# One tensor for own rows and kept sums in a decoder step on eight cores: own rows, chunk buffers and page fetches moved

## The diff under test

The change does these things:

- The core's own rows (high and low part), the two small places for mixed sums and `x_high` become one tensor, so that one access pattern reaches from the own rows to the sums kept in `x_high`. In the second sweep one product of 264 columns and one of 132 columns stand where two of 132 and two of 66 stood. The first sweep has the same two products as before, at other addresses.
- The own rows are laid out in groups of three slices, 256 columns for each part. Copying them takes eight instructions instead of four, and they stand later in ScalarE's order.
- Places 9 (`wide`) and 15 (`products`) take weight chunks in the query stage, up to chunks 13 and 12.
- The fetch of the key pages waits until chunk `("q", 5)` has been used, and that of the pool weights until the last early chunk of place 9 has been split.
- Chunk 5's high part is made before the square roots of the norm rather than after them.
- The normed attention output is written where the pooling output stood instead of over the own rows.

```diff
-XO = KD * XR + 8 * R
+OWN_IN = 3
+MIX0 = 5 * 512 + 256 + XR
+XO = MIX0 + 2 * 8 * R
-LEAD = 2 * XO + 2 * XP + 2 * T - 4 * CH
+LEAD = XO + 2 * XP + 2 * T - 4 * CH
+EARLY_LOADS = {15: 12, 9: 13}
-    slots, turns = list(BEGIN_SLOTS), [0, 1, 2]
+    slots, turns = list(BEGIN_SLOTS), [9, 0, 1, 2, 15]
-        while c > LAST_LOADS.get(turns[0], CHUNKS):
+        while c > (EARLY_LOADS if c < min(FIRST_LOADS) else LAST_LOADS).get(turns[0], CHUNKS):
...
-            xh = sb("x_high", [P, KD * T], F32R, where=front)
+            x_own = sb("x_high_own", [P, REACH], F32R, where=front)
+        xh, xo = x_own[:, 0:KD * T], x_own[:, REACH - XO:REACH]
...
+        def own_at(part_, k):
+            return k // OWN_IN * 512 + part_ * 256 + k % OWN_IN * XR
+        def own_and(dt, mixed):
+            at = REACH - XO + own_at(0, dt)
+            return bass.AP(x_own, at, [[REACH, P], [mixed - at, 2], [256, 2], [1, R]])
+        def both_moving(dt, i):
+            return own_and(dt, REACH - XO + MIX0 + dt % 2 * 8 * R + i * OWN)
+        def both_kept(dt, i):
+            return own_and(dt, dt * T + i * OWN)
...
-                        if g < KD:
-                            nc.tensor.matmul(ps[:, i, 0:4 * R], wh, both_moving(dt, i), start=dt == 0, stop=False)
-                            ins = nc.tensor.matmul(ps[:, i, 0:4 * R].rearrange("p (a l n) -> p a l n", a=2, l=2)[:, :, 0, :],
-                                                   wl, high_moving(dt, i), start=False, stop=dt == KD - 1)
-                        else:
-                            nc.tensor.matmul(ps[:, i, 0:2 * R], wh, own_moving(dt, 2), start=dt == 0, stop=False)
-                            nc.tensor.matmul(ps[:, i, 2 * R:4 * R], wh, kept_moving(dt, i, 2), start=False, stop=False)
-                            nc.tensor.matmul(ps[:, i, 0:R], wl, own_moving(dt, 1), start=False, stop=False)
-                            ins = nc.tensor.matmul(ps[:, i, 2 * R:3 * R], wl, kept_moving(dt, i, 1), start=False,
-                                                   stop=dt == KD - 1)
+                        both = (both_moving if g < KD else both_kept)(dt, i)
+                        nc.tensor.matmul(ps[:, i, 0:4 * R], wh, both, start=dt == 0, stop=False)
+                        ins = nc.tensor.matmul(ps[:, i, 0:4 * R].rearrange("p (a l n) -> p a l n", a=2, l=2)[:, :, 0, :],
+                                               wl, both[:, :, 0, :], start=False, stop=dt == KD - 1)
...
                 nc.scalar.activation(dummy, eps[0:R], ACT.Sqrt)
-                high_to(4)
+                high_to(5)
...
-                high_to(5)
-                copy_own(xoh, xh3)
                 high_to(6)
-                copy_own(xol, xl3)
                 act.wait_ge(S["neglam_step"], 1)
                 nc.scalar.activation(lam_two, lam_two, ACT.Exp).then_inc(S["lam_exped"], 1)
                 high_to(7)
                 take_q(0)
+                high_to(8)
+                copy_own(0, xh3)
+                high_to(9)
+                copy_own(1, xl3)
                 high_to(11)
...
-                    chunk_used(act, value_chunk(KD + 4 * s + 3))
                     act.wait_ge(S["o_normed"], s + 1)
                     k = slice(4 * s, 4 * s + 4)
-                    nc.scalar.activation(xoh[:, k, 0:R], o3[:, k, :], ACT.Copy, scale=g_sub).then_inc(S["o_high"], 1)
+                    nc.scalar.activation(poh[:, k, :], o3[:, k, :], ACT.Copy, scale=g_sub).then_inc(S["o_high"], 1)
...
                 pool.wait_ge(S["x_summed"], 2)
+                chunk_used(pool, AT["q", 5])
                 for n in range(NPG):
                     pool.indirect_dma_start(key_pages[:, n, :], None, cache_k,
...
-                pool.wait_ge(S["rotated"], 1)
+                low_wait(pool, EARLY_LAST, 1)
                 pool.dma_start(wide[:, 0:CH], w_pool).then_inc(S["wpool_landed"], 16)
```

More of the change, by code:

```diff
@@ L147 @@
 RAW_OF = {item: r for r, item in enumerate(STREAM)}
-LAST_OF = {slot: max(c for kind, c in STREAM if kind == "w" and raw_slot(RAW_OF[kind, c]) == slot) for slot in (10, 11, 12, 13)}
+LAST_OF = {slot: max(c for kind, c in STREAM if kind == "w" and raw_slot(RAW_OF[kind, c]) == slot) for slot in (10, 11, 12, 13, 15)}
+EARLY_LAST = max(c for kind, c in STREAM if kind == "w" and c < min(FIRST_LOADS) and raw_slot(RAW_OF[kind, c]) == 9)
 SPLIT_SWITCH = VP0 + 5
@@ L257, in layer @@
         wl_a = [sb(f"w_low{i}", [P, CH], F32R) for i in range(2)]
+        REACH = 2 * KD * T + 2 * XP + XO
         with ExitStack() as front:
-            xh = sb("x_high", [P, KD * T], F32R, where=front)
+            x_own = sb("x_high_own", [P, REACH], F32R, where=front)
+        xh, xo = x_own[:, 0:KD * T], x_own[:, REACH - XO:REACH]
         with ExitStack() as front:
@@ L276, in layer @@
         with ExitStack() as front:
-            xo = sb("own_split", [P, 2, XO], F32R, where=front)
+            sb("own_part", [P, XO], F32R, where=front)
             keys = sb("keys", [P, 2 * XP], where=front)
             tabs_sb = sb("rope_tables", [P, 2 * T], where=front)
+        with ExitStack() as front:
+            sb("under_p", [P, Q4], where=front)
+            ph = sb("p_high_sb", [P, 2, R], F32R, where=front)
+            pl = sb("p_low_sb", [P, 2, R], F32R, where=front)
         raw_d = sb("raw_own", [P, LEAD + 4 * CH])
@@ L299, in layer @@
         p_raw = msk[:, 0:2 * R]
-        ph = sb("p_high_sb", [P, 2, R], F32R)
-        pl = sb("p_low_sb", [P, 2, R], F32R)
         ps = ctx.enter_context(nc.psum_tensor("banks", [P, 8, Q4], F32))
@@ L317, in layer @@
         hh, hl = (acts[:, KD * T - i * n_h:KD * T - (i - 1) * n_h].rearrange("p (k t) -> p k t", k=KD) for i in (2, 1))
-        poh, pol = (xo[:, i, KD * XR:].rearrange("p (k t) -> p k t", k=PT) for i in range(2))
-        xoh, xol = (xo[:, i, 0:KD * XR].rearrange("p (k t) -> p k t", k=KD) for i in range(2))
+        poh, pol = (xo[:, MIX0 + i * 8 * R:MIX0 + (i + 1) * 8 * R].rearrange("p (k t) -> p k t", k=PT) for i in range(2))
+        def own_at(part_, k):
+            return k // OWN_IN * 512 + part_ * 256 + k % OWN_IN * XR
+        xoh, xol = ([xo[:, own_at(i, k):own_at(i, k) + XR] for k in range(KD)] for i in range(2))
         sq_x = [pages_a[:, i * XP:(i + 1) * XP] for i in range(2)]
@@ L396, in low_part, with by_slice @@
                               ALU.subtract).then_inc(S["w_low"], 1)
+        def own_and(dt, mixed):
+            at = REACH - XO + own_at(0, dt)
+            return bass.AP(x_own, at, [[REACH, P], [mixed - at, 2], [256, 2], [1, R]])
         def both_moving(dt, i):
[L400 to L414, removed]
+            return own_and(dt, REACH - XO + MIX0 + dt % 2 * 8 * R + i * OWN)
+        def both_kept(dt, i):
+            return own_and(dt, dt * T + i * OWN)
         def mixed_part(dt, part_):
-            at = KD * XR + 4 * (dt % 2) * R
-            return xo[:, part_, at:at + 4 * R].rearrange("p (h n) -> p h n", h=4)[:, :, 0:OWN]
+            at = MIX0 + dt % 2 * 8 * R + part_ * 256
+            return xo[:, at:at + 256]
         def kept_part(dt, part_):
             return xh3[:, dt, part_ * 4 * OWN:(part_ + 1) * 4 * OWN]
-        def own_rows(x):
-            return x[:, :, OWN0:OWN0 + R]
+        def by_slice(x):
+            return [x[:, k] for k in range(x.shape[1])]
         def mixed_sum(dt, s):
             return ps[:, 6 + dt % 2, 4 * s * OWN:4 * (s + 1) * OWN]
-        def by_head(x):
-            return x.rearrange("p (h n) -> p h n", h=4)
         def chunk_used(eng, c):
@@ L456, in _ @@
                         chunk_used(sync, GU0 - 1)
+                    elif c == min(FIRST_LOADS):
+                        sync.wait_ge(S["pout_ready"], 2)
                     elif kind == "w" and c in FIRST_LOADS and slot == 14:
@@ L468, in _ @@
                         sync.wait_ge(S["q_spread"], 4)
-                    elif slot == 9:
-                        sync.wait_ge(S["pout_ready"], 2)
                     elif slot in TURNED_READ:
@@ L530, in rows_chunk @@
                         w = slice(i * Q4, (i + 1) * Q4)
-                        ins = three(ps[0:m, bank, :], hi[:, k0 + i, 0:m], lo[:, k0 + i, 0:m], whs[s][:, w], wls[s][:, w],
+                        ins = three(ps[0:m, bank, :], hi[k0 + i][:, 0:m], lo[k0 + i][:, 0:m], whs[s][:, w], wls[s][:, w],
                                     first and i == 0, last and i == 3)
@@ L742, in pool_out_chunk @@
                         pe.wait_ge(S["h_pooled"], n - 1)
-                    rows_chunk(AT["wo", i], poh, pol, 4 * (i % 2), WO_OUT[n], R, i % 2 == 0, i % 2 == 1)
-                qh, ql = own_rows(xh3), own_rows(xl3)
+                    rows_chunk(AT["wo", i], by_slice(poh), by_slice(pol), 4 * (i % 2), WO_OUT[n], R, i % 2 == 0, i % 2 == 1)
+                qh, ql = (by_slice(x[:, :, OWN0:OWN0 + R]) for x in (xh3, xl3))
                 for i in range(4):
@@ L758, in _ @@
                         pe.wait_ge(S["qb_copied"], 4)
-                        pe.wait_ge(S["copied_own"], 4)
```

(28 more changed lines are left out.)

## What the kernel has to compute

```python
xn = rmsnorm(h, g_mix)
q, k, v, u = jnp.split(xn @ w_in, [ATTN_WIDTH, 2 * ATTN_WIDTH, 3 * ATTN_WIDTH], axis=-1)
q, k = rope(q, pos), rope(k, pos)                       # 16 query/key heads of 64
w = a[:, :, 0] - lam * a[:, :, 1]                       # difference of two softmaxes
o = rmsnorm(einsum('bhqk,bkhe->bqhe', w, v), g_sub) * (1.0 - lam_init)
pool_out = pool_mixer(u, prefix, ...)                   # window means, then w_pool
h = h + concatenate([o, pool_out], axis=-1) @ w_out     # 2048 x 2048
gate, up = split(rmsnorm(h, g_ffn) @ w_gate_up, 2, axis=-1)
h = h + (silu(gate) * up) @ w_down                      # 5632 wide
h = h + sigmoid(rmsnorm(h, g_ple) @ w_ple_gate) * (p_i @ w_ple_proj)
```

## Baseline

| | before |
|---|---|
| time, median of 3 runs | 841.38 us (840.54 to 842.23) |
| the profiled execution's own time | 835.81 us |
| span in the profile, slowest core | 834.0 us (cores 821.9 to 834.0) |
| TensorE busy | 775.5 us (93%) |
| VectorE busy | 610.7 us (73%) |
| ScalarE busy | 493.3 us (59%) |
| DMA | 221.79 MB, mean 266 GB/s |

### Profiler output for the unedited kernel

The page is one execution under the profiler, slowest core; times in us unless marked ns, Lnnn a source line. Parts: engine busy times, 40 slices in busy tenths (PEclk is TensorE's granted clock), DMA queues, the critical chain, the costliest instruction groups (busy, mean ns, idle before and its releaser), DMA issues.

```text
span 834.0 us, 10298 instructions; the slowest of 8 cores (821.9 to 834.0 us)
## 1 busy us (share of the span) xinstructions
PE 775.5 (93%) x3941; PEld 541.0 (65%) x3941; DVE 610.7 (73%) x706; ACT 493.3 (59%) x602; POOL 25.8 (3%) x32
## 2 busy tenths in 40 slices
PE   3969799899999999998999999999999999979995
PEld 3937677688588899964555555555555555545553
DVE  4769476845846652269898888888888877867795
ACT  5754334344443342156887777777778676666785
POOL 1012000010400000000000000000000000000000
PEclk9979999999999995589999999999999999999998
DMA  8939716456852627539999999999999999999991
GB/s 253 317 118 286 259 54 202 161 191 253 259 202 106 242 86 234 243 98 318 293 338 341 345 328 334 338 341 339 322 341 344 337 321 343 328 336 335 341 361 49
DMA packets 35332, 221.79 MB, mean 266 GB/s; under 512 B 3790, under 2 KB 4060, under 8 KB 10448
## 3 DMA queue, kind: packets, MB, share of 16 engines
q1 hardware_dynamic: 33044, 212.79, 76.0%
q0 software_dynamic: 2240, 8.35, 3.3%
HBM read 219.65 MB, written 1.47 MB: 265 GB/s over the span
## 4 chain that ended last, share of the span: by engine, by line
PE 60%; DMA 25%; DVE 9%; ACT 3%; issue 2%; SPq 1%; ACTq 0%; DVEq 0%
PE banks L498 12%; PE banks L499 11%; PE banks L500 11%; PE banks L516 8%; DMA raw<-in_weights 6%; PE banks L680 5%; DVE w_low L395 5%; DMA raw_own<-in_weights 5%; DMA raw_probs<-in_weights 4%; DMA raw_late<-in_weights 4%; DMA qu_rows<-in_weights 4%; DMA products<-in_weights 3%; PE banks L708 2%; PE banks L537 2%; ACT w_high L908 2%
## 5 line engine op out<-in xcount | busy, mean ns | idle before, releaser
L498 PE MATMUL banks<-w_high,activations 128*66 128x512 f32 x592 | 234.4, 396 | 13.4 <-DVE w_low L395 9.7
L500 PE MATMUL banks<-w_high,activations 128*66 128x512 f32 x592 | 232.6, 393 | 0.0
L499 PE MATMUL banks<-w_low,activations 128*66 128x512 f32 x592 | 232.5, 393 | 0.0
L395 DVE TENSOR_TENSOR w_low<-raw,w_high 128x1024 fp32r<-128x1024 f32 x130 | 153.1, 1219 | 36.6 <-ACT w_high L908 35.7
L908 ACT ACTIVATE w_high<-raw 128x1024 fp32r<-128x1024 f32 x130 | 132.0, 1052 | 47.7 <-PE banks L516 24.3
L498 PEld LDWEIGHTS banks<-w_high,activations 128*66 128x66 f32 x592 | 80.7, 136 | 72.9 <-DVE w_low L395 9.0
L500 PEld LDWEIGHTS banks<-w_high,activations 128*66 128x66 f32 x592 | 80.7, 136 | 56.4 <-issue 0.2
L499 PEld LDWEIGHTS banks<-w_low,activations 128*66 128x66 f32 x592 | 81.0, 137 | 53.3 <-issue 0.2
L395 DVE TENSOR_TENSOR w_low<-raw_own,w_high 128x1024 fp32r<-128x1024 f32 x84 | 98.5, 1219 | 15.9 <-ACT w_high L908 15.8
L908 ACT ACTIVATE w_high<-raw_own 128x1024 fp32r<-128x1024 f32 x84 | 85.5, 1053 | 18.9 <-DMA raw_own<-in_weights 10.3
L395 DVE TENSOR_TENSOR w_low<-raw_probs,w_high 128x1024 fp32r<-128x1024 f32 x44 | 51.6, 1219 | 8.6 <-ACT w_high L908 8.3
(11 more groups left out here) (255 smaller groups left out, 1168.1 us busy)
## 6 DMA issues: line engine op xcount, KB each, us to landing
raw<-in_weights SPq DMA_DIRECT2D x64, 1024.0 KB, 13.1
raw_own<-in_weights SPq DMA_DIRECT2D x42, 1024.0 KB, 28.6
raw_late<-in_weights SPq DMA_DIRECT2D x23, 1024.0 KB, 26.0
raw_probs<-in_weights SPq DMA_DIRECT2D x22, 1024.0 KB, 25.8
qu_rows<-in_weights SPq DMA_DIRECT2D x14, 1024.0 KB, 20.3
wide<-in_weights SPq DMA_DIRECT2D x14, 1024.0 KB, 24.7
queries<-in_weights SPq DMA_DIRECT2D x10, 1024.0 KB, 22.8
raw_x_high<-in_weights SPq DMA_DIRECT2D x7, 1024.0 KB, 12.3
```

Of the source, the lines that this page charges most:

```text
L395: eng.tensor_tensor(wls[s][:, q], raws[raw_slot(RAW_OF["w", c])][:, q], whs[s][:, q].bitcast(F32), ALU.subtract).then_inc(S["w_low"], 1)
L498: nc.tensor.matmul(out, hi, wh, start=first, stop=False)
L499: nc.tensor.matmul(out, hi, wl, start=False, stop=False)
L500: return nc.tensor.matmul(out, lo, wh, start=False, stop=last)
```

## Timing with the edit

Run time went down by 4.3%.

The changed kernel takes 805.0 us (803.25 to 806.58, 4 runs) against 841.2 us before, a ratio of 0.957 (95% interval 0.954 to 0.959): 36 us faster. The forecast was 813 us with a range of 803 to 826. In some executions of any kernel here two or four cores are granted a lower clock and end 10 to 18 us later than in the rest, so times are set beside times of the same kind wherever the clocks are on record.

A forecast was written before the change was run, and what follows sets the result against it. The prediction took the second value sweep as bound by TensorE's weight loads and the end by the DMA stream. 841.4 - 25 (sweep) - 3 (query stage) = 813 us, range 803 to 826.

The forecast's parts named there:

- step 4: Query stage, 77 to 90 us: two more places and later pages win perhaps 3 us; added ScalarE copies take some back.
- Step 1: Second value sweep: TensorE bound by weight loads, 54 us; two products take 14 us at full clock, about 28 at half.
- Step 2: Second value sweep: granted clock, 0.54 before, expected to stay up because twice the columns go with a weight load.
- Step 3: Behind the second sweep: DMA sets the end; of TensorE's 26 to 40 us, 25 of 29 us idle DMA time won.

The follow-up runs named there:

- the first four runs: Changed kernel with four sweep products back 864.97 us, query stage taken back 832.94, four products of 264 columns 845.72, later loads held 834.49; kernel before 872.79.

## Review

### Why the prediction was right, and where its sum was off

**The main cause.** In the second value sweep four short products on one pair of weight blocks became two longer ones. That halved the weight loads and kept the granted clock at 1.00 instead of 0.50, so a group took 0.235 us instead of 0.85 and the sweep 16 us instead of 52.4. That let the stream of weights run on: in the 69 us from the sweep's start the DMA was busy for a share of 0.96 instead of 0.58, 26 us more, and from the value part to the end every core became about as much faster, 26.7 us on average. The rest of the gain, on the cores that had it, came from the query stage (step 4). On a chip where the kernel before took 872.8 us, the changed kernel with the four products alone put back took 865.0 us; with the query part alone put back, and the two products kept, it took 832.9.

**Step 1, the sweep.** It was said to be bound by weight loads at half clock, 54 us in all, and to take 14 us with two products if the clock stays up. Right: 52.4 us before, whose first groups still ran at full clock, and 16 us after, with 0.235 us for each group of two products against 0.225 forecast, at a granted clock of 1.00. The Trainium skill, in "TensorE: Matmul & The Clock Gate", section "LDWEIGHTS (loading the stationary operand)", puts the nanoseconds of a load at its columns divided by 1.2, which gives an estimate of 107 ns for 128. This case agrees at full clock (four loads with their products in 0.45 us, two in 0.235) but not at half clock, where four loads took 0.85 us, 213 ns each; the measurement decides.

**Step 2, the clock.** It was expected to stay up because twice the columns would go with a weight load. Right, and shown: four products of 264 columns each, with as many weight loads as before, ran at 1.00 for 16 us on four cores and else at 0.81, and never at 0.50 (the lower level, 1.2 GHz), where four short products ran at 0.50 on the same chip. The loss before was in two factors of about two: at full clock four products took 0.45 us and two 0.235, and at half clock four took 0.85. The clock is the larger loss, as an estimate from these three times: 56 groups at half clock lost 0.40 us each to it, 22 us, and 64 groups lost 0.215 us each to the loads, 14 us, together the 36 us that the sweep became shorter.

**Step 3, what reaches the end.** It was said that the DMA and not TensorE sets the end behind the sweep, and that of TensorE's 26 to 40 us only 25 would be had. Right where the chip grants full clock there: TensorE gained 36 us in the sweep, and the time from the value part to the end fell by 26.7. With the sweep fast but the loads behind it held back for some 20 us, the kernel ended 22.6 us later than the changed one, 818.1 against 795.5 us, though TensorE's own work had not moved. It is not so everywhere: on a chip with a granted clock of 0.81 in the feed-forward part on four cores and 0.88 on the others, TensorE was busy for 425 of 425 us on the core looked at, its stream was through 43 us before the end, and the sweep's whole gain, 36 to 38 us, came through. The same loads held back there made the cores at 0.81 only 5 us longer. The forecast left this second regime out.

**Step 4, the query stage.** This is the term that was mis-sized. It was put at 3 us, from 4.5 us of TensorE's idle time between 77 and 90 us. On the four cores that kept full clock in the changed kernel the value part began 9.5 us earlier on average (6 to 15 us), and on the four with a clock of 0.81 in that stage no earlier at all. The forecast looked at one stretch only. Much of the stage's idle time lay between 34 and 62 us, where TensorE waited 8 us (core 4; 8.4 on core 0) while the DMA ran at a share of 0.50 to 0.58, and where the two more places and the later pages let the stream run at 278 to 299 GB/s. By 62 us core 0 had begun 310 products in the changed kernel; the kernel before had begun about as many by 68 us, so some 6 of the 8.5 us that this core gained lie there. What the added copies on ScalarE cost was not measured apart.

**The sum.** 25 + 3 was forecast, 28 us. On the four cores at full clock the traces show 26.5 + 9.5, 36 us (their spans fell from 827.6 to 791.6 us on average); on the other four, which end last, 26.9 and nothing, 26 us. So the slowest cores of the two profiles are 29 us apart. That the difference of the medians is 36.2 us is no proof of the first sum: the four untraced executions of the kernel before took 840.5 to 842.2 us, the profiled one 835.8, and where their 5 us lie stays open. On another chip, with full clock on all cores, the gain was 33 us (828.4 to 795.5).

**What stays open.** The parts of the query change (the places, the pages, the earlier copy of chunk 5) weren't tried apart from each other. The four products weren't put back on a chip at full clock, so the sweep's part of the gain there rests on the traces and on the held loads. That a sweep of 28 us would have done as well as one of 16 wasn't seen on a chip at full clock.

### What to carry to other kernels

Where weight loads fill TensorE's time, look at the columns that go with each load: one access pattern that reaches over two operands halved the loads here and kept the clock at 1.00 instead of 0.50, and of the two the clock was worth more. Then ask what the end is made of: at full clock the stream of weights was, and only the 26 us in which the DMA had stood idle could be won; at a clock of 0.81 TensorE was, and its whole 36 us were won. Hold the loads back on purpose for a known time, and the end tells which of the two it is. For a sum over a stage, add up the idle time of the whole stage and not of its largest wait.

### What the runs showed of the hardware that was not expected

A granted clock between the two levels. In the first profile of the changed kernel, cores 2 to 5 ran most of the query stage at 0.81, and the other four at 1.00. Core 4 and then core 0, from 140 to 160 us:

```profile
140.00:160.00 20.00, 18.66 (x104) 15.00 (x103) 17.72 (x24) 8.41 (x12) 0.00 (x0) 0.81 0.41 139
```

```profile
140.00:160.00 20.00, 19.09 (x117) 14.68 (x118) 11.70 (x14) 8.11 (x12) 2.31 (x4) 1.00 0.79 241
```

The cores at 0.81 reached the row mixing at 227 to 228 us and the others at 214 to 218, so on them the gain of the query stage was taken back; they are the four that ended last (801.1 to 804.8 against 787.7 to 795.7 us). In every execution on record the cores with the lower clock came in pairs: 0 and 1, 2 and 3, 4 and 5 or 6 and 7. On the chip of the first four runs the feed-forward part ran at 0.81 on cores 4 to 7 and at about 0.88 on cores 0 to 3; with the loads held back, cores 0 to 3 rose to 0.99 from 500 to 700 us, where TensorE was busy for 188 of 200 us and the DMA for all of it.
